# One ScalarE table set fetched per group of Exp and Ln steps, and the stick-breaking row copy one tick later

## The chip, the cores and the metric

The kernel runs on 1 core of a Trainium2 chip. The metric is device time in microseconds of one launch. Before the change, three runs gave 1603.84, 1605.76 and 1611.13 us, median 1605.76.

## The reference

One post-norm decoder layer over x of 512 tokens by 1024 channels, float32:

```
proj = x @ w_in                       # q,k,v,g,a of linear attention; q,k,v of stick-breaking
log_a = log_sigmoid(a_lr @ w_gla_gate + b) / 16
o_gla = rms_norm(gla(q, k, v, log_a)) * silu(g)          # 4 heads, chunks of 64
z = q.k / sqrt(64)                                       # 8 heads, strictly causal
A[t,s] = sigmoid(z_ts) * prod_{s<j<t} (1 - sigmoid(z_tj))
o_sb = rms_norm(A @ v)
x = layer_norm(ALPHA * x + concat(o_gla, o_sb) @ w_out)
# PEER: per token and head (8 heads) top 16 of 128+128 sub-key scores, then top 16 of 256 sums
out = sum over 128 experts of softmax(score) * gelu(u_e . x) * v_e
x = layer_norm(ALPHA * x + out)
```

What matters here: stick-breaking needs log(1 + exp(-|z|)) and an exp of the summed logs, the norms need x^(-1/2) (made as exp(-0.5 ln x)), the router needs exp, the experts need gelu. These are different functions of ScalarE, which holds one table set at a time.

## The kernel before, in words

**Blocks and ticks.** The 512 tokens are four blocks of 128 (one token per partition). In the expert stage each token of a block has 128 slots; for each slot GpSimd issues one indirect DMA (`L593`) that gathers a row pair (u and v, 8 KB) for each of the 128 tokens, 1 MB in all, into a ring of 8 buffers. Two slots are one *tick*; a block has 64 ticks, so there are 256 ticks and 512 gathers. In a tick VectorE makes two dots u.x (`dots`, L1318), ScalarE turns them into gelu, multiplies them by the gate (L1076) and writes a diagonal matrix per slot (L1082) (`weigh`, L1066-1082), and TensorE multiplies that with the v half and sums in PSUM banks 0 and 1 (`values`, L848). Some slots are added by VectorE instead (`add`, L1331). GpSimd may refill a buffer only when `values` or `add` of the row in it is done.

**One hand-written order.** `PLAN` (L280-317) is one list of steps; every engine walks it and does its own part, so each engine's order is fixed, and a step that waits holds up all that stands behind it on its engine. `opening()` does the projections and block 0 up to its first routing. Everything else for the later blocks is put into ticks: `window(0)` (ticks of block 0) carries the rest of the projections, linear attention of blocks 1 to 3 and stick-breaking of block 1; `window(1)` carries stick-breaking and output projection of blocks 2 and 3. In tick t of a window the plan has `dots`, then the steps placed at t, then `weigh` and `values`, then the `add` of the tick before.

**Stick-breaking steps**, placed by `stick()` (L172-192) on a grid of 2 (window 0) or 3 ticks (window 1): `z` (TensorE, scores of one 128x128x4 tile), `log` (ScalarE `softplus_log`, L955-971: Abs, Exp, Ln), `sp` (VectorE), `sums` (TensorE, L707 and L708), `w` (ScalarE `weights`, L973-981: Exp), `av` (TensorE, L723). z tiles rotate over 3 banks, so `z` of a tile waits for the `w` three tiles earlier. There are 20 tiles: 2 in the opening, 4 in window 0, 14 in window 1.

**Rows turned.** `turned_rows()` (L195-199) places for each block `copy_sb`, `squares` (VectorE), `roots` (ScalarE, L999-1005), `gate` and `turn` (VectorE, then TensorE transposes, L768) one tick after roots, and `copy_oT` (ScalarE, four copies, L1018) two ticks after roots. `finish()` (L202-216) places the four `mix` steps (output projection, L788), the later two not before `turned`, and `residual`, `root` (L1022-1027), `turn_x1` and `copy_x1T` behind them. SyncE loads the weight pieces of `mix` and `query` in plan order, three ahead (L525-530).

**Routing** of one head every 8 ticks, among it `query` (TensorE), `copy_q`, `query_T`, `copy_qT`, `scores`, `best` (VectorE, L1270-1280) and, a tick later, `gate_exp` (ScalarE, L1054-1056).

**Table sets on ScalarE.** Where a step calls `preload_act_table_set` it does so behind its `wait_ge`, so the load carries that wait:

```
act.wait_ge(z_ready, n + 1)
act.preload_act_table_set("natural_log_exp_and_others")
st(a.activation(buf, bank[Z_BANK[n]][:], ACT.Abs))
```

`log`, `roots`, `root` and `decay_log` do that each time, whatever set is there. `weights`, `gate_exp`, `decay_exp`, Gelu and Silu have no such call; the compiler puts a load ahead of the activation where the set that is there lacks the function, and that load stands ahead of the activation's own wait.

Of the kernel before, what the change touches and what calls it, by code (L numbers as in the profile page):

```python
# [166 lines left out]
def grid(t, g):  # L167

    return -(-t // g) * g
# [25 lines left out]
def turned_rows(b, t, g):  # L195

    r = grid(t + 1, g)
    return [(t, ("copy_sb", b)), (t + 1, ("squares", (b, 1))), (r, ("roots", (b, 1))), (r + 1, ("gate", (b, 1))),
            (r + 1, ("turn", (b, 1))), (r + 2, ("copy_oT", (b, 1)))]


def finish(blocks, ts, g):  # L202

    out = []
    for b in blocks:
        out += turned_rows(b, ts[b], g)
    t, n, b = ts[blocks[-1]], len(blocks), blocks[0]
    turned = grid(t + 1, g) + 2
    third = max(turned, t + 2 * n)
    out += [(t, ("mix", (b, 0))), (t + n, ("mix", (b, 1))), (third, ("mix", (b, 2))), (third + n, ("mix", (b, 3)))]  # L210
    t = grid(third + n + 2, 2)
    for b in blocks:
        out += [(t - 1, ("residual", b)), (t, ("variance", b)), (t, ("root", b)), (t + 1, ("normalise", b)),
                (t + 1, ("turn_x1", b)), (t + 2, ("copy_x1T", b))]
        t += 2
    return out, t + 1
# [109 lines left out]
def hybrid_layer(nc, x, xT, w_in, w_gate, b_gate, gains, w_out, ln, w_query, keysT, experts, out):  # L326
    ctx = ExitStack()
    with ctx:
# [3 lines left out]
        def sem(name):  # L332
            return ctx.enter_context(nc.semaphore(name))
# [80 lines left out]
        def wT(n):  # L414
            return sp[2 + n] if n < 2 else wT_late[n % W_BUFS]
# [41 lines left out]
        ms_ready, rs_ready, gated, turned, oT_copied, mixed, mix_used, var1, rstd1, x1_ready = (  # L457
            sem(n) for n in ("ms_ready", "rs_ready", "gated", "turned", "oT_copied", "mixed", "mix_used", "var1", "rstd1",
                             "x1_ready"))
# [432 lines left out]
        def _(act):  # L892
            a = nc.scalar
            st = Steps(act, act_steps)

            def evacuate(i):
                g, side, j = TILES[i]
                act.wait_ge(proj_done, i + 1)
                src = bank[PROJ_BANK[i]]
                if g in ("qs", "ks"):  # L900
                    a.activation(tokens[g], src[:], ACT.Copy).then_inc(ev_done, 1)
                elif g == "qk":
                    a.activation((qgT, kgT)[j // 2][:, j % 2, :], src[:], ACT.Copy).then_inc(ev_done, 1)
                elif g == "a":
                    act.wait_ge(made, 1)
                    a.activation(aT, src[0:RANK, :], ACT.Copy).then_inc(ev_done, 1)
                elif g == "gg":
                    a.activation(gg[:, j, :], src[:], ACT.Silu).then_inc(ev_done, 1)
                else:
                    a.activation({"vg": vg, "vs": vs}[g][:, j, :], src[:], ACT.Copy).then_inc(ev_done, 1)  # L910
# [7 lines left out]
            def evacuate_rest(g):  # L918
                act.wait_ge(p2_done, KC * (PASS_2.index(g) + 1))
                for j in range(3 if g in ("gg", "vs") else 4):  # L920
                    bk = bank[PASS_2_BANK + j]
                    if g == "gg":
                        ins = a.activation(gg[:, j + 1, :], bk[:], ACT.Silu)
                    elif g == "vs":
                        ins = a.activation(vs[:, j + 1, :], bk[:], ACT.Copy)
                    else:
                        dst, scale = {"qs": (qsT, SD ** -0.5), "ks": (ksT, 1.0)}[g]
                        ins = a.activation(dst[:, j, P:SEQ], bk[:, 0:REST], ACT.Copy, scale=scale)
                ins.then_inc(p2_copied, 1)

            def decay_log(_):
                act.wait_ge(bg_in, 16)
                act.preload_act_table_set("natural_log_exp_and_others")
                for hp in range(2):
                    act.wait_ge(u_ready, hp + 1)
                    a.activation(ecum[:, hp, :], bank[7 - hp][:], ACT.Abs, bias=bg[:, hp:hp + 1]).then_inc(u_abs, 1)  # L936
                act.wait_ge(u_abs, 2)
                st(a.activation(ecum, ecum, ACT.Exp, scale=-1.0))
                st.wait()
                a.activation(ecum, ecum, ACT.Ln, bias=1.0).then_inc(decay_logged, 1)  # L940

            def decay_exp(_):
                act.wait_ge(cumulated, 2)
                a.activation(egrow, cum, ACT.Exp, scale=-1.0 / GATE_TEMP).then_inc(decay_exped, 1)
                a.activation(ecum, cum, ACT.Exp, scale=1.0 / GATE_TEMP).then_inc(decay_exped, 1)
                act.wait_ge(diff_made, 1)
                a.activation(t2, t2, ACT.Exp, scale=1.0 / GATE_TEMP).then_inc(decay_exped, 1)
# [7 lines left out]
            def softplus_log(n):  # L955
                act.wait_ge(z_ready, n + 1)
                if n >= SP_BUFS:
                    b, par, _ = SB_TILES[n - SP_BUFS]
                    act.wait_ge(zc_ready, TILE1[b, par] + 1)
                if n == 2:  # L960
                    act.wait_ge(p2_done, KC * len(PASS_2))
                    act.wait_ge(av_ready, 2)
                if n == 3:
                    act.wait_ge(go_ready, 2 * NB)
                buf = sp[n % SP_BUFS]
                act.preload_act_table_set("natural_log_exp_and_others")  # L966
                st(a.activation(buf, bank[Z_BANK[n]][:], ACT.Abs))
                st.wait()
                st(a.activation(buf, buf, ACT.Exp, scale=-1.0))
                st.wait()  # L970
                a.activation(buf, buf, ACT.Ln, bias=1.0).then_inc(l_ready, 1)

            def weights(n):  # L973
                act.wait_ge(zc_ready, n + 1)
                if n == 2:
                    act.wait_ge(turned, ORD["turn", (NB - 1, 0)])
                    act.wait_ge(go_ready, 2 * NB)
                if n >= W_BUFS:
                    b, par, _ = SB_TILES[n - W_BUFS]
                    act.wait_ge(av_ready, 2 * b + par + 1)  # L980
                a.activation(wT(n), bank[Z_BANK[n]][:], ACT.Exp).then_inc(w_exp, 1)

            def copy_gla(b, par):
# [15 lines left out]
            def roots(b, i):  # L999
                act.wait_ge(ms_ready, ORD["squares", (b, i)])  # L1000
                m = ms[:, (slice(0, GH), slice(GH, GH + SH))[i]]
                act.preload_act_table_set("natural_log_exp_and_others")
                st(a.activation(m, m, ACT.Ln))
                st.wait()
                a.activation(m, m, ACT.Exp, scale=-0.5).then_inc(rs_ready, 1)
# [15 lines left out]

            def root(b, value, var_sem, root_sem):  # L1022
                act.wait_ge(var_sem, b + 1)
                act.preload_act_table_set("natural_log_exp_and_others")
                st(a.activation(value[:], value[:], ACT.Ln))
                st.wait()
                a.activation(value[:], value[:], ACT.Exp, scale=-0.5).then_inc(root_sem, 1)
# [25 lines left out]

            def gate_exp(b, h):  # L1054
                act.wait_ge(best_ready, b * PH + h + 1)
                a.activation(eb, best, ACT.Exp, bias=nbest, accum_out=esum).then_inc(gexp, 1)  # L1056

            def start_acc(b):
# [7 lines left out]
            def weigh(g):  # L1066
                b, i0 = g // TICKS, g % TICKS * GROUP
                s0 = i0 % RING
                act.wait_ge(dot_done, g + 1)
                if g == 0:  # L1070
                    act.wait_ge(su_ready, 7)
                st(a.activation(acts[:, s0:s0 + GROUP], dots[:, s0:s0 + GROUP], ACT.Gelu))  # L1072
                st.wait()
                for i in range(i0, i0 + GROUP):
                    s, col = i % RING, (b % 2) * SLOTS + i
                    ins = a.activation(wts[:, s:s + 1], acts[:, s:s + 1], ACT.Copy, scale=gates[:, col:col + 1])  # L1076
                ins.then_inc(wt_done, 1)
                act.wait_ge(wt_done, g + 1)
                for i in range(i0, i0 + GROUP):
                    s = i % RING  # L1080
                    if not is_added(b, i):
                        a.activation(diag[:, s, :], ident[:], ACT.Copy, scale=wts[:, s:s + 1]).then_inc(diag_done, 1)  # L1082
# [345 lines left out]
```

## Time and profile before

| | us |
|---|---|
| runs (3) | 1603.84, 1605.76, 1611.13; median 1605.76 |
| the profiled execution's own time | 1607.75 |
| its span | 1605.8 |
| mean granted TensorE clock | 0.94 of full |

| engine | busy us | share | instructions |
|---|---|---|---|
| PE | 1304.9 | 81% | 3588 |
| DVE | 1115.9 | 69% | 2460 |
| ACT | 626.9 | 39% | 1634 |
| POOL | 593.9 | 37% | 529 |

PE is TensorE, PEld its weight loads, DVE VectorE, ACT ScalarE, POOL GpSimd, SP SyncE. L12 is line 12 of the kernel. The span lies 1.95 us under the execution's own time. Times in rows count from the span's start. Window 0 is at 155 to 538 us, window 1 at 538 to 932 us, and the last two windows take the rest. An idle time in brackets is that of the engine just before the instruction, with what ended it. "Share" of the DMA is the mean busy share of its 16 engines and reads 1.01 to 1.04 where they never stop.

### The profile page before, as it was taken

What the parts mean: (1) busy time and instruction counts of PE and PEld (TensorE: products, weight loads), DVE (VectorE), ACT (ScalarE), POOL (GpSimd) and SP (SyncE); (2) the same over time, 40 slices, a digit from 0 to 9 for tenths busy, and PEclk for the clock granted to TensorE, in tenths of its full rate; (3) what the DMA queues carried; (4) which work ended last, traced back from release to release, by engine and by line L of the source; (5) the groups of instructions that cost most, each with busy time, mean ns of one, the idle gap of its engine ahead of it and who ended that gap; (6) DMA issues with size and microseconds to landing.
All of it is one profiled execution on the core that took longest, in us unless ns stands there. A gap on an engine that the chain in (4) does not pass through costs nothing.

```text
span 1605.8 us, 12408 instructions
## 1 busy us (share of the span) xinstructions
PE 1304.9 (81%) x3588; PEld 633.5 (39%) x3588; DVE 1115.9 (69%) x2460; ACT 626.9 (39%) x1634; POOL 593.9 (37%) x529
## 2 busy tenths in 40 slices
PE   8997999979777888888968898778766777777775
PEld 3444455434333344444434444444422232223222
DVE  0226778868678766677877776788888877777644
ACT  0341333475233475665333343333333433333322
POOL 0001334424244332434435344444454444444441
PEclk9998999989899999999988899999998899999999
DMA  8456999999999988889998999999999999999994
GB/s 282 173 172 243 398 387 393 412 414 409 404 415 416 414 345 326 353 347 400 410 398 351 416 417 417 416 397 404 415 421 421 404 410 422 422 422 421 421 419 205
DMA packets 118900, 607.51 MB, mean 378 GB/s; under 512 B 11680, under 2 KB 37296, under 8 KB 53168
## 3 DMA queue, kind: packets, MB, share of 16 engines
q0 software_dynamic: 73728, 536.90, 81.6%
q1 hardware_dynamic: 45104, 69.82, 12.4%
q8 instruction: 28, 0.46, 0.1%
q14 instruction: 40, 0.33, 0.1%
HBM read 604.59 MB, written 2.10 MB: 378 GB/s over the span
## 4 chain that ended last, share of the span: by engine, by line
PE 42%; DMA 37%; ACT 7%; DVE 7%; issue 4%; POOL 2%; SPq 0%; DVEq 0%; POOLq 0%; ACTq 0%
DMA ring<-in_experts_dram,idx 33%; PE bank L848 19%; PE bank L816 5%; DMA wst<-in_w_query_dram 3%; PE bank L618 3%; PE bank L788 3%; PE bank L647 3%; DVE ring L1318 2%; POOL ring L593 2%; PE bank L615 2%; PE bank L649 2%; ACT small L1076 1%; PE bank L708 1%; ACT diag L1082 1%; PE bank L707 1%
## 5 line engine op out<-in xcount | busy, mean ns | idle before, releaser
L848 PE MATMUL bank<-ring,diag 128*128 128x512 f32 x1648 | 824.6, 644 | 256.3 <-ACT diag L1082 246.8
L593 POOL DMA_INDIRECT ring<-in_experts_dram,idx x512 | 591.0, 1154 | 981.7 <-PE bank L848 620.3
L848 PEld LDWEIGHTS bank<-ring,diag 128*128 128x128 f32 x1648 | 320.3, 204 | 696.5 <-ACT diag L1082 358.5
L1318 DVE CUSTOM_DVE_ANT_0 ring<-ring,linear_sb 128x1024 f32<-128x1024 f32 x256 | 310.1, 1223 | 176.8 <-DMA ring<-in_experts_dram,idx 175.0
L1318 DVE CUSTOM_DVE_ANT_0 ring<-ring,x_first 128x1024 f32<-128x1024 f32 x256 | 308.6, 1222 | 131.9 <-DMA ring<-in_experts_dram,idx 131.2
L1072 ACT ACTIVATE small<-small 128x2 f32<-128x2 f32 x256 | 52.0, 203 | 642.3 <-DVE small L1318 642.0
L1082 ACT ACTIVATE diag<-ident,small 128x128 f32<-128x128 f32 x412 | 148.4, 396 | 8.4
L1331 DVE SCALAR_TENSOR_TENSOR acc<-ring,small,acc 128x1024 f32<-128x1024 f32 x100 | 127.9, 1279 | 8.1 <-DVE small L1308 4.5
L1076 ACT ACTIVATE small<-small 128x1 f32<-128x1 f32 x512 | 122.8, 287 | 8.4
L816 PE MATMUL bank<-wst,x1T 128*128 128x256 f32 x384 | 91.2, 393 | 6.5 <-DMA wst<-in_w_query_dram 6.5
L816 PEld LDWEIGHTS bank<-wst,x1T 128*128 128x128 f32 x384 | 75.4, 198 | 26.9 <-issue 16.8
L1072 ACT ACT_TABLE_LOAD x55 | 70.6, 1283 | 1.0
L618 PE MATMUL bank<-ring 128*128 128x512 f32 x112 | 50.2, 595 | 0.0
L1318 DVE DVE_READ_ACCUMULATOR2_ANT small<- 128x1 f32 x512 | 42.4, 83 | 0.0
L1135 DVE TENSOR_SCALAR ln<-bank,bg 128x512 f32<-128x512 f32 x2 | 1.4, 748 | 53.1 <-ACT acc L936 53.1
L788 PE MATMUL bank<-wst,ogT 128*128 128x512 f32 x80 | 36.8, 603 | 0.0
L615 PE MATMUL bank<-ring,wst 128*128 128x512 f32 x64 | 30.1, 634 | 6.3 <-DMA wst<-in_w_in_dram 6.3
L1262 DVE MAX8 small<-rt 128x8 f32<-128x128 f32 (+1 forms) x96 | 32.6, 339 | 3.3
L1056 ACT ACT_TABLE_LOAD x27 | 34.6, 1283 | 0.5
L966 ACT ACT_TABLE_LOAD x20 | 25.7, 1283 | 12.5 <-PE bank L697 11.0
L618 PEld LDWEIGHTS bank<-ring 128*128 128x128 f32 x112 | 20.6, 190 | 24.7 <-issue 24.7
L816 PE MATMUL bank<-wst,stick_sb 128*128 128x256 f32 x128 | 28.9, 379 | 0.0
(187 smaller groups left out, 1081.1 us busy)
## 6 DMA issues: line engine op xcount, KB each, us to landing
wst<-in_w_query_dram SPq DMA_DIRECT2D x24, 1024.0 KB, 21.9
wst<-in_w_out_dram SPq DMA_DIRECT2D x12, 1024.0 KB, 9.8
ring<-in_w_in_dram SPq DMA_DIRECT2D x4, 2048.0 KB, 10.3
wst<-in_w_in_dram SPq DMA_DIRECT2D x8, 1024.0 KB, 13.8
ring<-in_experts_dram,idx POOLq DMA_INDIRECT x512, 12.1
ring<-in_xT_dram SPq DMA_DIRECT2D x4, 512.0 KB, 6.8
wst<-in_w_in_dram SPq DMA_DIRECT2D x4, 512.0 KB, 7.6
wst<-in_w_in_dram SPq DMA_DIRECT2D x1, 2048.0 KB, 9.4
```

Source lines behind the costliest of these rows:

```text
L593: g.indirect_dma_start(rows[s], None, experts, bass.IndirectOffsetOnAxis(ap=idx[:, col:col + 1], axis=0)).then_inc(landed[s], 16)
L615: mm = t.matmul(bk[:], w_buf[g][:, k, j * P:(j + 1) * P], xT_sb[:, k, :], start=k == 0, stop=k == KC - 1)
L618: mm = t.matmul(bk[:], xT_sb[:, k, j * P:(j + 1) * P], w_buf[g][:, k, :], start=k == 0, stop=k == KC - 1)
L647: mm = t.matmul(bk[:], xT_rest[k][:, j * P:(j + 1) * P], w, start=k == 0, stop=k == KC - 1)
L788: mm = t.matmul(bank[MIX_BANKS[m][half]][:], oT, wo[:, k, half * 512:(half + 1) * 512], start=q == MIX_ORDER[b][0] and k == 0, stop=q == M ...
L816: mm = t.matmul(bank[ROUTE_BANK][:, i * QW:(i + 1) * QW], x1T_of[m][:, k, :], wq[:, k, :], start=k == 0, stop=k == KC - 1)
L848: mm = t.matmul(bank[n][:], diag[:, s, :], rows[s][:, D + n * 512:D + (n + 1) * 512], start=VALS[m] == (VALS[b * SLOTS - 1] if b else 0) + ...
L1072: st(a.activation(acts[:, s0:s0 + GROUP], dots[:, s0:s0 + GROUP], ACT.Gelu))
L1076: ins = a.activation(wts[:, s:s + 1], acts[:, s:s + 1], ACT.Copy, scale=gates[:, col:col + 1])
L1082: a.activation(diag[:, s, :], ident[:], ACT.Copy, scale=wts[:, s:s + 1]).then_inc(diag_done, 1)
L1318: ins = v.tensor_tensor_reduce(u, u, x_sb[b], 1.0, 0.0, ALU.mult, ALU.add, dots[:, s:s + 1])
L1331: v.scalar_tensor_tensor(out=acc[:], in0=rows[s][:, D:2 * D], scalar=wts[:, s:s + 1], in1=acc[:], op0=ALU.mult, op1=ALU.add).then_inc(add_ ...
```

## The change

A small record in ScalarE's program (`table`) says which set was asked for last. `exp_and_log()` issues the load of the set with Exp and Ln only when the record says another. It stands where `log`, `roots`, `root` and `decay_log` had their unconditional load, and also in `weights`, `gate_exp` and `decay_exp`, behind their waits (in `weights` behind all of them). Silu and Gelu set the record to another value. In the plan, `copy_oT` of the stick-breaking rows goes one tick later (three after roots instead of two), and the third `mix` not before that.

```diff
-            (r + 1, ("turn", (b, 1))), (r + 2, ("copy_oT", (b, 1)))]
+            (r + 1, ("turn", (b, 1))), (r + 3, ("copy_oT", (b, 1)))]
...
-    turned = grid(t + 1, g) + 2
+    turned = grid(t + 1, g) + 3
...
+            table = [None]
+
+            def exp_and_log():
+
+                if table[0] != "exp_and_log":
+                    act.preload_act_table_set("natural_log_exp_and_others")
+                table[0] = "exp_and_log"
+
...
                 elif g == "gg":
+                    table[0] = "silu"
...
             def decay_log(_):
-                act.preload_act_table_set("natural_log_exp_and_others")
+                exp_and_log()
...
             def decay_exp(_):
                 act.wait_ge(cumulated, 2)
+                exp_and_log()
...
             def softplus_log(n):
                 buf = sp[n % SP_BUFS]
-                act.preload_act_table_set("natural_log_exp_and_others")
+                exp_and_log()
...
             def weights(n):
                     act.wait_ge(av_ready, 2 * b + par + 1)
+                exp_and_log()
                 a.activation(wT(n), bank[Z_BANK[n]][:], ACT.Exp).then_inc(w_exp, 1)
...
             def roots(b, i):
-                act.preload_act_table_set("natural_log_exp_and_others")
+                exp_and_log()
...
             def root(b, value, var_sem, root_sem):
-                act.preload_act_table_set("natural_log_exp_and_others")
+                exp_and_log()
...
             def gate_exp(b, h):
                 act.wait_ge(best_ready, b * PH + h + 1)
+                exp_and_log()
...
             def weigh(g):
                     act.wait_ge(su_ready, 7)
+                table[0] = "gelu"
                 st(a.activation(acts[:, s0:s0 + GROUP], dots[:, s0:s0 + GROUP], ACT.Gelu))
```

## Rows read from the trace of the kernel before

**Rows 1.** Busy time, clock and DMA by stretches: columns in the first line
```profile
core 0: us, PE busy (x) PEld busy (x) DVE busy (x) ACT busy (x) POOL busy (x), PEclk, DMA share, GB/s
...
575.00:735.00 160.00, 134.66 (x438) 71.35 (x437) 112.70 (x247) 108.29 (x212) 54.83 (x48) 0.90 0.87 341
...
840.00:850.00 10.00, 8.87 (x23) 5.30 (x24) 9.76 (x22) 5.29 (x14) 2.05 (x2) 0.66 0.53 217
850.00:1560.00 710.00, 545.46 (x1323) 248.71 (x1321) 524.93 (x1194) 244.83 (x746) 309.65 (x276) 0.94 1.01 415
```

**Rows 2.** Waits from 572 to 735 us: us in total, times, longest
```profile
DVE ring L1318 <- DMA ring<-in_experts_dram,idx: 29.0, 17, 5.8
...
PE bank L848 <- ACT diag L1082: 22.2, 7, 6.8
```

**Rows 3.** The chain that ended last, 572 to 735 us: start, us, what
```profile
by line: PE bank L848 24.0%; ACT L966 8.7%; PE bank L707 8.6%; PE bank L708 6.3%; PE bank L723 5.8%; ACT L1072 5.5%; PE bank L694 5.3%; issue 5.0%; ACT sp_sb L969 4.3%; ACT sp_sb L967 4.1%; ACT L981 3.2%; ACT small L1076 3.0%; ACT diag L108
...
583.37 5.92 PE bank L848 x8
...
595.72 3.43 PE bank L848 x8
...
660.92 1.28 ACT L1002
...
674.96 0.60 PE bank L768 x4
...
684.70 0.21 ACT small L1072
...
685.91 5.86 PE bank L848 x8
...
711.17 1.09 PE bank L694 x8
```

**Rows 4.** Groups of ScalarE's table loads by line, whole run
```profile
L1056 ACT ACT_TABLE_LOAD x27 | 34.6, 1283 | 0.5
L966 ACT ACT_TABLE_LOAD x20 | 25.7, 1283 | 12.5 <-PE bank L697 11.0 <-PE bank L694 1.2
L981 ACT ACT_TABLE_LOAD x13 | 16.7, 1283 | 5.3 <-PE bank L723 5.1
L1002 ACT ACT_TABLE_LOAD x8 | 10.3, 1283 | 19.0 <-DVE ms L1204 18.9
```

**Rows 5.** ScalarE in order of time around one weights step, 690 to 698 us
```profile
690.64 1.28 ACT L981 ACT_TABLE_LOAD   x1
695.23 0.60 ACT L981 ACTIVATE linear_sb<-bank 128x512 f32<-128x512 f32 x1 [3.30 <-PE bank L708]
697.36 1.28 ACT L966 ACT_TABLE_LOAD   x1 [1.53 <-PE bank L697]
```

**Rows 6.** TensorE in order of time, the values step of tick 15, window 1
```profile
643.82 1.98 PE L848 MATMUL bank<-ring,diag 128*128 128x512 f32 x4 [0.61 <-ACT diag L1082]
```

**Rows 7.** ScalarE in order of time, the copy of block 2's rows
```profile
675.58 1.14 ACT L1018 ACTIVATE osT<-bank,gT 128x128 f32<-128x128 f32 x4 [8.87 <-PE bank L768]
```

**Rows 8.** The opening's layer norm, in order of time
```profile
117.79 1.28 ACT L1024 ACT_TABLE_LOAD   x1 [10.62 <-DVE rstd L1238]
...
122.30 0.44 PE L799 MATMUL bank<-ident,x_first 128*128 128x128 f32 x2 [0.85 <-DVE x_first L1245]
```

**Rows 9.** ScalarE in order of time, one router exp in the third window
```profile
1350.28 1.28 ACT L1056 ACT_TABLE_LOAD   x1
1351.72 0.31 ACT L1056 ACTIVATE small<-small 128x16 f32<-128x16 f32 x1 [0.15 <-DVE small L1280]
...
1354.01 0.20 ACT L1072 ACTIVATE small<-small 128x2 f32<-128x2 f32 x1 [0.58 <-DVE small L1318]
```

**Rows 10.** DMA issues: line, engine, KB each, median us from issue to landing
```profile
ring<-in_experts_dram,idx POOLq DMA_INDIRECT x512, 12.1
```

**Rows 11.** TensorE in order of time, the query step of tick 40, window 0
```profile
409.37 2.05 PE L816 MATMUL bank<-wst,x1T 128*128 128x256 f32 x4 [5.56 <-DMA wst<-in_w_query_dram]
```

More of the change, by code:

```diff
@@ L922, in evacuate_rest @@
                     if g == "gg":
+                        table[0] = "silu"
                         ins = a.activation(gg[:, j + 1, :], bk[:], ACT.Silu)
```

## Prediction

> **What bounds the kernel now.** I read the DMA's share by stretches first. From about 160 us on the 16 DMA engines are full nearly everywhere, and they pass 415 GB/s from 850 to 1560 us [rows 1]: 512 gathers of 1 MB are what those stretches consist of, and a faster ScalarE gives them nothing. Two holes stand out: 575 to 735 us, share 0.87 and 341 GB/s, and 840 to 850 us, 0.53 [rows 1]. The first one is worth 160 x (1.01 - 0.87) / 1.01 = 22 us, the second 10 x 0.48 = 5 us. So the question is what holds up the gathers from 575 to 735, the ticks in which blocks 2 and 3 do their stick-breaking. The waits show TensorE waiting 22.2 us there in 7 waits for ScalarE's diagonal matrices, and VectorE 29.0 us for rows that were asked for late [rows 2]. The chain of waits then gives the loop: it runs through TensorE and ScalarE in turn (`sums`, `w`, `log`, `log`, gelu, diag, `values`), with next to no DMA in it, and the loads in `log`, L966, are 8.7% of 163 us = 14.2 us of it, eleven loads [rows 3]. With the load in `roots` at 660.92 [rows 3] that is twelve.
>
> **Part 1: fewer loads.** A load takes 1.283 us [rows 4]. Following the plan's order with a record of the set: of the 20 loads in L966, 18 go (a `log` behind another `log` or behind a `w` finds the set there), of the 8 in L1002 three, of the 8 in `root` one: 22 loads, 28 us of ScalarE. Where each lies decides. Five go in the opening (two `log`, two `roots`, one `root`), three in window 0's stick-breaking, under a full DMA, and fourteen in window 1, of which twelve are those on the chain; the other two lie beside TensorE's work.
>
> On the chain, 12 x 1.283 = 15.4 us. Not all is returned. In tick 15 TensorE waited only 0.61 us [rows 6], so 0.7 of that 1.28 is lost. In tick 24 two loads go, but the second `log` then finds its scores not made: they come half a 3.43 us pair and 1.09 us [rows 3], so 2.8 us, behind the first one's scores, while a `log` of three activations of 0.60 [rows 5] takes 1.9: 0.9 lost. Another 0.2 goes where the first `log` of that tick starts behind the moved load. Sum: **-13.6 us**.
>
> **Part 2: the load moved behind a wait.** In `w` and in `gate_exp` the compiler's load ran while the engine waited; now it carries the wait. For `w` that costs up to 1.28 us in five of the 13 [rows 4]. The clearest: the load at 690.64 was over 3.30 us before its sums came at 695.23, and now would start at 695.23. But the `log` behind it waited 1.53 us for its scores anyway and then loaded [rows 5]; that load is gone, so Exp with its load (1.88 us) fits beside the scores. I take 0 beyond the 0.2 above; the far end is 5 x 1.28 = 6.4 us. For `gate_exp`, 27 loads; in most the wait ended 0.15 us after the load, as in the row, so the exp comes 1.28 later, and the gelu load behind it too. That gelu had 0.58 us to spare [rows 9], so the diag comes 0.70 later, once in eight ticks; where the spare time is 1.8 us, nothing. Eleven such ticks x 0.70 = 7.7 us is the far end. All but one or two lie where the DMA is full, and a gather takes 12.1 us from issue to landing [rows 10] though 1 MB at 415 GB/s passes in 2.5 us: some four rows are queued ahead of it, which covers 0.7. I take 0; without that cover the loop of (c) below is left.
>
> A rule bears on the price of a load. The rows give 1.283 us, and of the 12.5 us that ScalarE was idle before the 20 loads of L966, 12.2 ended with TensorE's scores [rows 4]. The Trainium skill ("ScalarE: Activation LUTs", What ACT_TABLE_LOAD costs) adds about 1.38 us of drain to each switch, 2.66 us in all; by that, an estimate from the page, the twelve would be 32 us. No row shows such a drain, so the sum goes by the 1.283.
>
> **Part 3: the copy a tick later.** In tick 20 of window 1 ScalarE stood 8.87 us before the copy of block 2's rows [rows 7], because TensorE reached the transposes only after two sums and a score step; queued behind were gelu and diag of tick 20, whose dots were long there, and then `w`, `w` and `log` of tick 21. With the copy behind these, gelu of tick 20 runs in that time, both `w` (with their load) follow the sums as they come, and `log` starts soon after its scores. From the end of the scores at 674.96 to the gelu of tick 21 at 684.70 [rows 3] now take 9.74 us. After: 0.9 (the second `w`), 1.9 (log), 1.14 (copy), 1.28 (gelu load), 0.1: 5.3 us, about when VectorE has its dots too. Of the 4.4 saved, 1.28 is the load already counted: **-3.2 us**. The bounds are 0 (VectorE's queue waits for the same TensorE through the router's scores, so the dots could be last) and 8.9. Nobody needs the copied rows of block 2 before the third mix, 18 ticks on. Block 3's copy now stands in the tick of its mix; TensorE is many us behind ScalarE there, so 0. Block 1's third and fourth mix go a tick later, still ahead of `residual`: 0. This also swaps the order of two weight pieces on SyncE's queue: the last query of block 0 is fetched before the third mix, one step earlier than now. Its 5.56 us wait for that DMA [rows 11] should go. That stretch has a full DMA, so 0 for the time; POOL's own order is unchanged.
>
> **Part 4: the opening.** Four of its five removed loads lie beside TensorE's packed projections. The fifth, in `root`, is on the path, but TensorE had fill until 0.85 us before the transposes [rows 8]: **-0.85 us** of the 1.28.
>
> **Part 5: the clock.** After the long waits TensorE runs at the lower level: the values pairs at 583.37 and 685.91 took 5.92 and 5.86 us against 3.43 at 595.72 [rows 3]. The waits before them shrink. Between nothing and two times 2.4 us; the first wait stays above 4 us and the second falls to about 2, so I take half of one: **-1.1 us**.
>
> Sum: 13.6 + 3.2 + 0.85 + 1.1 = 18.75 us off the profiled execution's 1607.75, whose span is 1605.8: 1589.0 us. That execution lies 2 us above the median of the runs shown, well inside their spread. What comes next as the bound: the hole's 22 us would be nearly closed, TensorE's queue and the DMA being almost level there, and behind 735 us the DMA is full as before, so what was won stays won.
>
> **Rivals.**
> (a) The copy and the clock give nothing, only the loads do: 13.6 + 0.85 = 14.5, 1593.3 us. For it: VectorE's queue in tick 20. Chance 0.15.
> (b) The chain shortens, but rows then land late, and the wait becomes VectorE's for the DMA (29.0 us of it are there now [rows 2]): TensorE is busy 134.66 of 160 us and the DMA needs 138, so bursts of issues could eat most. With three quarters eaten, 1603 us. To this belongs that the change doesn't do what it says, the compiler adding its own load ahead of an Exp anyway. Against that: behind L966's load the Exp of L969 has none of its own, and only 13 of 20 `w` had one [rows 4]. Chance 0.13.
> (c) Slower: the moved loads of `gate_exp` decide. Should the loop of eight ring rows have no reserve, so that each diag late is a row late, 24 exps behind a wait cost 24 x 1.28 = 30.8 us against the 18.75 won: 1607.75 + 12.0 = 1619.8 us. It decides once 0.78 us of each 1.28 gets through (18.75 / 24). The 0.58 us of spare time [rows 9] is below that, so gelu is pushed; a DMA share of 1.01 [rows 1] speaks against it reaching the gathers. Chance 0.06.
> (d) More: the loop gets so short that both holes close. 22 + 5 + 0.85 = 28 us: 1579.9. This is also where the skill's dearer switch would end, the hole being the limit. Chance 0.06.
> The forecast itself, 1584 to 1593, has 0.60.
>
> **How the numbers follow.** The predicted time is the likeliest case, 1589. The range goes down to 1580, where both holes are closed, and up to 1600, which takes in (a) and half of (b): with (c), most of (b) and half of (d) some 0.2 is left out. Half a per cent, 8 us, is about what a measurement of this kernel can tell from no change. Faster by more: forecast, (a) and (d), 0.81; within it: (b), 0.13; slower: (c), 0.06.
>
> **What the profile after would show.** 22 of ScalarE's table loads gone, 12 of them from that stretch's chain. DMA share from 575 to some 717 us at 0.95 or more instead of 0.87. No wait of 8.9 us before the copy. Router exps: idle time before the load, not behind it, and gelu's spare time at 0. The first gather 0.85 us earlier. It is wrong in Part 3 if the gelu of tick 21 comes over 7 us behind its scores; wrong in the cover of Part 2 if the DMA share behind 850 us falls below 1.00; and wrong as a whole if TensorE's waits for diag in that stretch stay near 22 us.

## The result and the profile after

The changed kernel takes 1589.1 us in the median of 18 runs, the kernel before 1607.21 us in 18 runs beside it: ratio 0.989, 95% interval 0.9875 to 0.9905, so 15 to 20 us faster. The profiled execution took 1586.17 us, its span is 1584.0 us.

ScalarE's loads of table sets, by line (the helper's line stands for all that it issues):

```profile
L901 ACT ACT_TABLE_LOAD x56 | 71.8, 1283 | 90.9 <-DVE small L1294 40.4 <-DVE rstd L1252 23.1 <-DVE ms L1218 16.0
L1086 ACT ACT_TABLE_LOAD x55 | 70.6, 1283 | 1.0
```

The 27 + 20 + 13 + 8 loads of [rows 4], with eight of `root` and two of the decay, are now 56: 22 fewer, and gelu's 55 are all there. In the second line gelu's loads have almost no idle time before them, because the compiler puts them ahead of gelu's wait; in the first line 90.9 us of idle time stand *before* the loads: the wait now comes first.

The stretch of window 1 that was 160 us long, and the ones around it:

```profile
core 0: us, PE busy (x) PEld busy (x) DVE busy (x) ACT busy (x) POOL busy (x), PEclk, DMA share, GB/s
...
575.00:717.00 142.00, 128.94 (x443) 69.83 (x441) 110.17 (x239) 90.72 (x200) 58.93 (x48) 0.96 0.96 381
...
820.00:835.00 15.00, 12.74 (x49) 9.11 (x50) 14.66 (x29) 8.24 (x19) 3.31 (x3) 0.89 0.76 297
835.00:1540.00 705.00, 547.60 (x1298) 247.06 (x1297) 519.78 (x1191) 244.23 (x746) 321.03 (x276) 0.93 1.01 416
```

Against [rows 1] the DMA share rose from 0.87 to 0.96, TensorE's granted clock from 0.90 to 0.96, and ScalarE was busy 90.7 instead of 108.3 us. The second hole moved but is still there, and behind it the DMA is as full as it was. From the dots of tick 0 to those of tick 48 of window 1 the kernel before needed 849.7 - 540.8 = 308.9 us, this one 830.8 - 542.1 = 288.7: 20.2 us less, nearly the whole difference of the two profiles. By tick 32, where the stretch is over, 17.8 us of them were there (204.4 us from tick 0 before, 186.6 after). A second profile of the changed kernel gave 290.9 for ticks 0 to 48.

What is waited for there, and what the chain is made of:

```profile
ACT small L1086 <- DVE small L1332: 29.4, 11, 5.5
...
DVE ring L1332 <- DMA ring<-in_experts_dram,idx: 26.7, 17, 5.6
...
PE bank L848 <- ACT diag L1096: 13.3, 6, 4.6
```

```profile
by line: DMA ring<-in_experts_dram,idx 27.9%; PE bank L848 21.2%; PE bank L816 7.2%; issue 5.7%; POOL ring L593 4.2%; PE bank L723 3.9%; PE bank L694 3.7%; PE bank L707 3.6%; PE bank L708 3.1%; ACT L901 2.7%; ACT L1086 2.7%; ACT sp_sb L980 
```

TensorE's waits for diag fell from 22.2 [rows 2] to 13.3 us, and ScalarE now waits 29.4 us for VectorE's dots. In the chain the loads of the Exp and Ln set are 2.7% of 145 us, 3.9 us, where those of `log` alone were 14.2 [rows 3], and gathers are 27.9% of it. I read this as the loop through TensorE and ScalarE having become short enough that rows in flight hold it up in places. By the share of 0.96, of the 22 us that the stretch was worth some 7 are left: 142 x (1.01 - 0.96) / 1.01.

### The profile page after: what moved, and what is told of

Read it like the earlier page. It is cut to its first block, busy times and chain, and to the rows that moved or that the text cites. A ratio compares the mean times of both kernels' runs of the same rounds, so it can differ in the third digit from the quotient of the medians.

```text
span 1584.0 us, 12386 instructions
## 1 busy us (share of the span) xinstructions
PE 1307.1 (83%) x3588; PEld 634.5 (40%) x3588; DVE 1112.9 (70%) x2460; ACT 597.6 (38%) x1612; POOL 610.4 (39%) x529
## 4 chain that ended last, share of the span: by engine, by line
PE 41%; DMA 39%; DVE 8%; ACT 5%; issue 5%; POOL 2%; SPq 0%; POOLq 0%; DVEq 0%; ACTq 0%
DMA ring<-in_experts_dram,idx 37%; PE bank L848 19%; PE bank L816 5%; PE bank L618 4%; PE bank L788 3%; PE bank L647 3%; DVE ring L1332 2%; POOL ring L593 2%; PE bank L615 2%; PE bank L649 2%; DMA wst<-in_w_query_dram 2%; ACT small L1090 1%; DVE acc L1345 1%; ACT diag L1096 1%; PE bank L708 1%
## 5 line engine op out<-in xcount | busy, mean ns | idle before, releaser
L848 PE MATMUL bank<-ring,diag 128*128 128x512 f32 x1648 | 833.0, 651 | 235.5 <-ACT diag L1096 228.0
L593 POOL DMA_INDIRECT ring<-in_experts_dram,idx x512 | 607.5, 1187 | 943.4 <-PE bank L848 580.1
L848 PEld LDWEIGHTS bank<-ring,diag 128*128 128x128 f32 x1648 | 324.9, 206 | 683.0 <-ACT diag L1096 337.3
L901 ACT ACT_TABLE_LOAD x56 | 71.8, 1283 | 90.9 <-DVE small L1294 40.4
L816 PE MATMUL bank<-wst,x1T 128*128 128x256 f32 x384 | 90.7, 391 | 3.1 <-DMA wst<-in_w_query_dram 3.1
L1086 ACT ACT_TABLE_LOAD x55 | 70.6, 1283 | 1.0
L1276 DVE MAX8 small<-rt 128x8 f32<-128x128 f32 (+1 forms) x96 | 32.6, 339 | 3.3
L1271 DVE MAX8 small<-rt 128x8 f32<-128x128 f32 (+1 forms) x80 | 27.5, 344 | 1.2
```

Source lines behind the costliest of these rows:

```text
L593: g.indirect_dma_start(rows[s], None, experts, bass.IndirectOffsetOnAxis(ap=idx[:, col:col + 1], axis=0)).then_inc(landed[s], 16)
L816: mm = t.matmul(bank[ROUTE_BANK][:, i * QW:(i + 1) * QW], x1T_of[m][:, k, :], wq[:, k, :], start=k == 0, stop=k == KC - 1)
L848: mm = t.matmul(bank[n][:], diag[:, s, :], rows[s][:, D + n * 512:D + (n + 1) * 512], start=VALS[m] == (VALS[b * SLOTS - 1] if b else 0) + ...
```

## The experiments

Each ratio is to the kernel before, run beside it on the same chip.

**1. Only the table record**, the plan as before:

```diff
-            (r + 1, ("turn", (b, 1))), (r + 3, ("copy_oT", (b, 1)))]
+            (r + 1, ("turn", (b, 1))), (r + 2, ("copy_oT", (b, 1)))]
...
-    turned = grid(t + 1, g) + 3
+    turned = grid(t + 1, g) + 2
```

> Only the table record, the plan as before. Theory (the chain through TensorE and ScalarE from 575 to 735 us sets the pace, twelve loads on it): 13.6 us from the loads, 0 to 2 from the clock, some 15 in all, ratio to before 0.990 to 0.992, and the wait before the copy of block 2's rows stays near 9 us. Rival (the copy did most, the loads are hidden): less than 6 us, ratio above 0.996. Rival (loads did all of the 18 us): ratio 0.988 to 0.989.

Ratio 0.9902 (0.9878 to 0.9926), 15.8 us: the first theory's size. But the wait before the copy is not 9 us:

```profile
657.76 1.14 ACT L1030 ACTIVATE osT<-bank,gT 128x128 f32<-128x128 f32 x4 [5.86 <-PE bank L768]
...
665.46 0.20 ACT L1086 ACTIVATE small<-small 128x2 f32<-128x2 f32 x1
```

With the loads gone, TensorE comes to the transposes sooner, and the stall has shrunk from 8.87 [rows 7] to 5.86 us. From the copy's start to tick 21's gelu are 7.70 us.

**2. Only the plan's change**: the two `+ 3` of the change in the kernel before, every load as it was.

> Only the plan's change, every load as before. Theory: the copy is worth 3.2 us by itself, ratio 0.997 to 0.999; the 8.9 us wait before the copy is gone, and gelu of tick 20 comes some 8 us earlier, but gelu of tick 21 only about 4. Rival (the whole wait of 8.9 us comes back): ratio near 0.994. Rival (the router's scores hold VectorE, so nothing): 1.000.

Ratio 0.9971 (0.9954 to 0.9987), 4.7 us, with 2 to 7 in the interval. ScalarE in the same place:

```profile
677.01 1.28 ACT L966 ACT_TABLE_LOAD   x1 [0.48 <-PE bank L694]
...
680.13 1.13 ACT L1018 ACTIVATE osT<-bank,gT 128x128 f32<-128x128 f32 x4
...
682.57 0.20 ACT L1072 ACTIVATE small<-small 128x2 f32<-128x2 f32 x1
```

The copy waits for nothing, and gelu comes 5.6 us behind its scores (which end 0.03 us before the first row) though the load of `log` is still among them; it was 9.74 [rows 3]. By itself the move does what it says.

**3. The later copy in window 1 alone**, the changed kernel otherwise:

```diff
-            (r + 1, ("turn", (b, 1))), (r + 3, ("copy_oT", (b, 1)))]
+            (r + 1, ("turn", (b, 1))), (r + 3 if b > 1 else r + 2, ("copy_oT", (b, 1)))]
...
-    turned = grid(t + 1, g) + 3
+    turned = grid(t + 1, g) + (3 if b > 1 else 2)
```

> The changed kernel with block 1's copy and third and fourth mix back at their old ticks, so the order of query and mix in window 0 is the old one; blocks 2 and 3 keep the later copy. Theory (window 0 lies under a full DMA): the same time as the changed kernel within 2 us, ratio to before 0.988 to 0.990, though the wait of 5.6 us for the query's weights comes back in tick 40. Rival (the swap in window 0 gives or takes something): 3 us or more from the changed kernel.

Ratio 0.9897 (0.9875 to 0.9919): no difference to the changed kernel that these runs can tell. The 5.56 us wait for the query's weights [rows 11] is gone from the changed kernel; in its place TensorE waits for the scaled rows:

```profile
PE bank L768 <- DVE os L1225: 4.9, 1, 4.9
PE bank L848 <- ACT diag L1096: 0.6, 1, 0.6
```

These are its two waits from 380 to 430 us in the changed kernel. With block 1's steps at their old ticks the wait for the weights is back there, at 3.6 us.

**4. All loads of that set ahead of the waits**, in `log`, `weights`, `roots`, `root` and `gate_exp`, as here:

```diff
             def gate_exp(b, h):
-                act.wait_ge(best_ready, b * PH + h + 1)
                 exp_and_log()
+                act.wait_ge(best_ready, b * PH + h + 1)
```

> The changed kernel with the load of the Exp and Ln set ahead of the step's waits in log, weights, roots, root and gate_exp. Theory: the last layer norm's root gets its 1.28 us, and of the loads that were waited for in window 1 another 1 to 3 us come back, so 2 to 4 us below the changed kernel, ratio to before 0.986 to 0.988; the router's exps give nothing, as the DMA is full there. Rival (the exposed router loads cost the changed kernel 0.7 us in eleven ticks): 8 us or more below it, ratio 0.984 or less.

Ratio 0.9878 (0.9855 to 0.9901). The loads do run in the waits now: the idle time before the 56 of them fell from 90.9 to 1.0 us. The ratio is the first theory's value, but the interval holds the changed kernel's 0.989 too. It excludes 8 us and more below that: the exposed loads cost little.

**5. The changed kernel once more.**

> The changed kernel itself, for a second profile and as the partner of the runs beside it. Theory: ratio to before 0.988 to 0.990; in the second profile the stretch from tick 0 to tick 48 of window 1 is again shorter than before by 15 to 21 us, the rest of the difference to before being scatter of window 0.

Ratio 0.9881 (0.9856 to 0.9905); ticks 0 to 48 of window 1 took 290.9 us, 18.0 less than before.

**6. Two loads in a row in `log`**, the kernel before with a second call behind the first for the tiles of window 1.

> The kernel before, with one more load in each of the 14 log steps of window 1. Theory (each load there is on the chain): some twelve of them cost their 1.28 us, 14 to 18 us in all, ratio 1.009 to 1.012. Rival (a switch costs 2.66 us, drain and all): up to 30 us and more, ratio 1.018 or above. Rival (they lie beside other work): under 5 us, 1.003.

```profile
L966 ACT ACT_TABLE_LOAD x20 | 25.7, 1283 | 12.0 <-PE bank L697 10.8 <-PE bank L694 1.0
```

Still 20 loads: the second of two adjacent ones is not there. Whether the compiler or the chip drops it the runs don't show. The run is the kernel before over again, and its ratio of 1.001 (0.9993 to 1.0028) shows what the comparison makes of no change. It says nothing about the theories.

**7. Two loads in a row in `gate_exp`** of the changed kernel, the same way.

> The changed kernel with a second load behind the wait of every router exp, so that 32 exps and the gelus behind them come another 1.28 us later. Theory (the rows queued in a full DMA cover it): under 4 us in all, ratio to before 0.988 to 0.991. Rival (c) (each late diag is a late row): 15 us or more, ratio 0.998 or above.

Ratio 0.9893 (0.9866 to 0.9919), but for the same reason only the five exps that had needed no load got one. Inconclusive, and done anew in 10.

**8. Gelu and diag first.** ScalarE alone holds back a tick's weights, log, roots and row copy steps until its `weigh` is done:

```diff
-            for step, arg in PLAN:
+            def weigh_first(plan):
+                held = None
+                for step, arg in plan:
+                    if step == "dots":
+                        held = []
+                    if held is not None and step in ("w", "log", "roots", "copy_oT"):
+                        held.append((step, arg))
+                        continue
+                    yield step, arg
+                    if step == "weigh":
+                        yield from held
+                        held = []
+
+            for step, arg in weigh_first(PLAN):
```

> The changed kernel, ScalarE alone walking each tick in another order: gelu and diag of the tick first, then its weights, log, roots and row copy steps. Theory (gelu behind the stick-breaking steps holds the ring): TensorE's waits for diag from 575 to 717 us fall below 8 us and the remaining hole shrinks, 2 to 6 us below the changed kernel, ratio 0.985 to 0.988. Rival (TensorE then waits for log and weights in place of diag): equal or slower, ratio 0.989 or above.

Ratio 0.9882 (0.9849 to 0.9914): no gain, as the rival said. TensorE's waits from 572 to 717 us:

```profile
PE bank L707 <- DVE sp_sb L1206: 5.3, 4, 2.6
...
PE bank L848 <- ACT diag L1096: 4.5, 2, 2.8
...
PE bank L708 <- DVE sp_sb L1206: 3.4, 2, 2.7
```

Its waits for diag fell from 13.3 to 4.5 us, and 8.7 us of waits came up for what follows `log`. The sum is the same. The order isn't the only difference, though: it also brought two more loads of each set, 58 and 57 in place of 56 and 55, 5.1 us of ScalarE in all, so a small gain of the order alone could be hidden behind them.

**9. A load set apart**, in the kernel before, between Abs and Exp:

```diff
                 st(a.activation(buf, bank[Z_BANK[n]][:], ACT.Abs))
                 st.wait()
+                if n >= 6:
+                    act.preload_act_table_set("natural_log_exp_and_others")
```

> The kernel before, with one more load between Abs and Exp of each of the 14 log steps of window 1 (a load straight behind a load fell away, so this one stands apart). Theory (each load on that chain is on the path, at 1.283 us): 12 to 14 of them, 14 to 18 us slower, ratio 1.008 to 1.011. Rival (a switch costs 2.66 us with a drain): 30 us and more, 1.018 or above. Rival (the twelve loads are hidden and the gain came from elsewhere): under 5 us, below 1.004.

```profile
L966 ACT ACT_TABLE_LOAD x20 | 25.7, 1283 | 10.1 <-PE bank L697 9.3 <-PE bank L694 0.5
L970 ACT ACT_TABLE_LOAD x14 | 18.0, 1283 | 0.3
```

Ratio 1.0136 (1.0116 to 1.0155): 22 us (19 to 25) for 14 loads of 1.283 us, 18.0 in all. The loads of that chain are on the path, with at least their full time. The total of 22 us, 1.56 per load, is above my range of 14 to 18 and far below the 37 us of 2.66 each. Where the further 4 us come from is open. All 14 loads lie between 560 and 754 us, and in the one profile ticks 0 to 48 of window 1 took 325.6 us, 16.7 more than the 308.9 before: no more than the loads' own time. In the stretch TensorE's granted clock was 0.88 instead of 0.90, and it waited 31.1 us for diag, where it had been 22.2 [rows 2]:

```profile
575.00:757.00 182.00, 143.03 (x450) 74.46 (x448) 114.54 (x250) 127.59 (x228) 58.35 (x51) 0.88 0.80 309
```

**10. A small copy and a second load behind the wait of each router exp**, in the changed kernel:

```diff
                 act.wait_ge(best_ready, b * PH + h + 1)
                 exp_and_log()
+                a.activation(small[:, 470:471], ident[:, 0:1], ACT.Copy)
+                act.preload_act_table_set("natural_log_exp_and_others")
```

> The changed kernel with a small copy and a second load behind the wait of each router exp, 32 in all, so that each exp and the gelu behind it comes 1.5 us later than in the changed kernel. Theory (rows queued in a full DMA cover it): at most 4 us in all, ratio to before 0.988 to 0.991. Rival (c) (each late diag is a late row): 32 x 1.5 us, at least half of it, 20 us and more, ratio 1.000 or above.

All 32 loads are there, 41.1 us of them; ratio 0.9911 (0.9893 to 0.993), 3.4 us above the changed kernel's by the middle values. Of 48 us of added delay at most 7 or so reached the end. Rival (c) of the prediction is out.

**11. Only the table record, once more.**

> The table record without the plan's change, once more, for the copy's share with the fewer loads in place. Theory of the prediction: 3.2 us behind the changed kernel, ratio to before 0.9905 to 0.992. Rival, after the runs so far (fewer loads bring TensorE to the transposes sooner, so the copy's wait is shorter and part of its gain is taken already): 0 to 2 us behind, ratio 0.988 to 0.990.

Ratio 0.9894 (0.9872 to 0.9915). With run 1 the table record alone stands at 0.9898, the changed kernel with run 5 at 0.9887: the copy adds 1.8 us in the middle, and neither 0 nor 3.2 is excluded. The stall before the copy was 6.2 us this time.

**12. Only window 1's loads saved**: the record is forgotten before each `root`, and each `log` and `roots` that isn't part of window 1's stick-breaking:

```diff
                 buf = sp[n % SP_BUFS]
+                if n < 6:
+                    table[0] = None
                 exp_and_log()
```

> The changed kernel with its record forgotten before every log, roots and root outside window 1's stick-breaking, so that only the 14 loads of window 1 are saved, and the copy a tick later. Theory (all but 1 us comes from window 1): within 2 us of the changed kernel, ratio 0.988 to 0.990. Rival (the opening or window 0 gives a share): 4 us or more behind, ratio above 0.991.

Ratio 0.9909 (0.9891 to 0.9926), with 64 loads where the changed kernel has 56. That is 14.6 us (12 to 18) below the kernel before: window 1's loads and the later copy hold most of the 18 us. Whether the opening and window 0 give 1 us or 4 these runs can't say. Its ticks 0 to 48 of window 1 took 294.6 us, within what other profiles with the same loads saved there show (288.7 to 294.7). One profile of that stretch is good to about 3 us.

## Why the prediction came out right, and where a step missed

**What bounds the kernel.** Shown. Window 1 is where the time was (20.2 and 18.0 us in ticks 0 to 48 of two profiles, 17.8 and 16.9 of them by tick 32), and the chain's loads were on the path: run 9 adds loads and gets at least their full time, run 1 takes them away and gets 15.8 us.

**Part 1, fewer loads: -13.6.** Right in place, and in size as far as the runs can tell. With opening and clock I had 15.55 us for the record without the copy; runs 1 and 11 gave 15.8 (12 to 20) and 17.0 (14 to 21). Exactly 22 loads went.

**Part 2, loads behind waits: 0.** Right within what the runs can tell, and the mechanism is seen to the tenth. A router exp in the last windows, the place of [rows 9]:

```profile
1330.65 1.28 ACT L901 ACT_TABLE_LOAD   x1 [1.44 <-DVE small L1294]
1331.94 0.31 ACT L1069 ACTIVATE small<-small 128x16 f32<-128x16 f32 x1
...
1333.65 0.20 ACT L1086 ACTIVATE small<-small 128x2 f32<-128x2 f32 x1
```

The wait, which had stood behind the load (0.15 us), stands before it (1.44), and gelu's spare 0.58 us is gone. The DMA share behind 835 us is 1.01 as before, so no late row shows there. Runs 4 and 10 bound the cost from both sides: under 8 us for having the loads behind the waits, at most 7 or so for another 48 us of delay. The other half of this part, `w`, went as argued in the place of [rows 5]: the load starts at 679.83, behind 1.71 us of wait for the sums, and `log` behind it still waited 0.26 us for its scores.

**The price of a switch.** The Trainium skill ("ScalarE: Activation LUTs", What ACT_TABLE_LOAD costs) has 2.66 us per switch, drain included. The trace has 1.283 us per load and no drain beside it: in the rows under Part 3 the copy ends at 668.46, gelu's load, which does change the set, starts at 668.48, and gelu starts at 669.77, 0.01 us behind its end. Run 9 found 1.56 us per added load (1.3 to 1.8), knock-on and all, but those loads bring the set that is already there, so it bears on loads of that kind. Of the eleven loads of `log` on the chain four stand straight behind another `log` and are of that kind too; which set the compiler had chosen for `w`, ahead of the others, no row tells. By 2.66 us each the twelve would have been worth 32 us, and the record gave 15.8 and 17.0. Here the measurement decides: the 1.283 was the right term.

**Part 3, the copy: -3.2.** This step missed, in the changed kernel, by the mark that the prediction itself set (gelu of tick 21 over 7 us behind its scores). Here is ScalarE where the 8.87 us stall had been:

```profile
662.07 0.20 ACT L1086 ACTIVATE small<-small 128x2 f32<-128x2 f32 x1 [5.40 <-DVE small L1332]
...
663.24 1.28 ACT L901 ACT_TABLE_LOAD   x1
664.53 1.08 ACT L993 ACTIVATE linear_sb<-bank 128x512 f32<-128x512 f32 x2
...
667.34 1.12 ACT L1030 ACTIVATE osT<-bank,gT 128x128 f32<-128x128 f32 x4
668.48 1.28 ACT L1086 ACT_TABLE_LOAD   x1
669.77 0.20 ACT L1086 ACTIVATE small<-small 128x2 f32<-128x2 f32 x1
```

and TensorE's scores there:

```profile
660.95 1.16 PE L694 MATMUL bank<-stick_sb 64*128 64x128 f32 x8
```

The copy waits no more, but gelu of tick 20, which now stands first, waits 5.40 us for its dots; both `w`, whose sums had ended at 658.4 and 661.0, come only behind it. From the scores' end at 662.1 to gelu of tick 21 are 7.7 us, not 5.3. (In the second profile they are 7.1, with 4.43 us of wait; in the other profiles with the later copy and the record, those of runs 3, 7, 10 and 12, they are 5.1 to 7.4, with 3.2 to 4.8 us of wait for VectorE.) The prediction had said that the dots of tick 20 were "long there". This is the second of its two dots in the kernel before, in run 1 and in the changed kernel:

```profile
667.35 1.22 DVE L1318 CUSTOM_DVE_ANT_0 ring<-ring,linear_sb 128x1024 f32<-128x1024 f32 x1
```

```profile
656.03 1.23 DVE L1332 CUSTOM_DVE_ANT_0 ring<-ring,linear_sb 128x1024 f32<-128x1024 f32 x1 [1.18 <-DMA ring<-in_experts_dram,idx]
```

```profile
660.81 1.22 DVE L1332 CUSTOM_DVE_ANT_0 ring<-ring,linear_sb 128x1024 f32<-128x1024 f32 x1 [1.18 <-DMA ring<-in_experts_dram,idx]
```

In the kernel before it ended 7.0 us ahead of the copy's start (675.58 [rows 7]). With the loads gone, in run 1, it ended 0.5 us ahead of it (657.76): the stall of 5.86 us before the copy was there, but it held gelu up by little, as gelu had no dots before. So in the changed kernel 5.40 us of it came back as a wait for VectorE: 1.18 us for a row, the rest VectorE's own steps. This is VectorE's queue in tick 20, which the prediction had given as the reason for its rival (a). With the record alone (run 1) the distance from the scores' end to gelu of tick 21 was 8.4 us (657.1 to 665.5), so that the later copy took 0.7 us from it, and not the 3.1 that the prediction's own numbers give (9.74 - 5.32 - 1.28). So the step that failed is that I took this saving from the trace of the kernel before and added it to the loads' as if the two were independent. In the times the overlap is likely, not proven: the copy gave 4.7 us alone (2 to 7) and 1.8 on top of the loads, where neither 0 nor 3.2 is excluded.

**Part 4, the opening: -0.85.** The load is gone and the first gather was issued at 139.3 us in the one profile and 140.6 in the other, 1.8 and 0.5 us earlier than at 141.1. Profiles of the same kernel differ by more than the term, but the means agree with it: 141.0 us in the five profiles of kernels that have that load, 139.9 in the nine of those without.

**Part 5, the clock: -1.1.** This step missed too, in its place. I expected the second of the two slow values pairs to come back to full speed, its wait falling from 6.1 to about 2 us. The wait was still 4.41, and both pairs stayed slow, 5.95 and 5.40 us against 3.43 for one at full speed:

```profile
581.65 5.95 PE L848 MATMUL bank<-ring,diag 128*128 128x512 f32 x8 [4.58 <-ACT diag L1096]
622.58 1.98 PE L848 MATMUL bank<-ring,diag 128*128 128x512 f32 x4 [1.20 <-ACT diag L1096]
654.74 1.99 PE L848 MATMUL bank<-ring,diag 128*128 128x512 f32 x4 [1.31 <-ACT diag L1096]
670.98 5.40 PE L848 MATMUL bank<-ring,diag 128*128 128x512 f32 x8 [4.41 <-ACT diag L1096]
```

The steps of one row at 622.58 and 654.74 ran at full speed, and the prediction had left them out. This is the first of them before, at the lower level behind its longer wait (the other took 3.78 us too, behind 1.77 us of wait):

```profile
627.10 3.78 PE L848 MATMUL bank<-ring,diag 128*128 128x512 f32 x4 [4.04 <-ACT diag L1082]
```

The granted clock of the stretch rose from 0.90 to 0.96, and TensorE was busy 128.94 instead of 134.66 us for about the same work (443 and 438 instructions): up to 5.7 us less, more than the 1.1. How much of these lay on the path wasn't tried.

The sum was 18.75 us, the measured difference 18.1 us (15 to 20). That it is so close is in part luck: by the middle values the copy gave less than its term and the record with its clock a little more. Afterwards the hole's share is 0.96, above the forecast's 0.95, with some 7 of its 22 us left; with the one other order of ScalarE's steps that was tried, in 8, it is 0.97, and the time no shorter than the runs can tell.

No experiment made a kernel that is clearly faster than the changed one: loads ahead of their waits (0.9878) and gelu first (0.9882) lie within its interval.

## What to carry to other kernels

Before costing a table load, find out on which side of the wait it stands: one behind a wait comes on top of it, and is paid if the chain runs there; one ahead of it may be hidden by the wait. A few microseconds of one engine's busy time can be worth their full length where two engines pass the work to and fro, while 41 us of loads elsewhere cost 3.4 us, and at most 7 or so; in this kernel the stretch in which the DMA share sinks told which is which. When a change takes away two stalls in one loop, cost the second one in the loop that the first has already shortened.

## What the runs showed of the hardware that was not expected

- The second of two table loads straight behind each other never appears in the trace (20 loads stayed 20), while a load whose set is already there is carried out at its full 1283 ns where an activation stands between (Abs in run 9, a copy in run 10).
- 14 such loads of 1.283 us on the chain cost 22 us (19 to 25), at least their sum of 18.0. The one profile shows 16.7 us of it in ticks 0 to 48 of window 1, where they stand.
